# The last expert's rows placed on their tokens by matmuls, with its transposes inside the block before

**Trace summary.** How to read it: one execution, slowest core, us unless ns; L and a number is a source line. 1 busy time by engine, 2 the same in 40 slices (tenths; PEclk the granted TensorE clock), 3 DMA queues, 4 the chain that set the end, 5 groups by cost and what they waited for, 6 DMA issues and landing times.

```text
span 1518.2 us, 23043 instructions
## 1 busy us (share of the span) xinstructions
PE 1445.4 (95%) x6797; PEld 1005.8 (66%) x6797; DVE 1215.3 (80%) x1560; ACT 1035.7 (68%) x1337; POOL 288.2 (19%) x110
## 2 busy tenths in 40 slices
PE   6999999999998889999999999999999999999993
PEld 4998999989887655655565565556555555555551
DVE  4575455655654789999999999999999999999992
ACT  4563434434444587888888788788878887888772
POOL 3000000000000010110100010335343534344530
PEclk9999999999999899999999999999999999999996
DMA  9854555645545499999999999999999999999983
GB/s 207 228 155 125 138 139 139 167 119 188 193 166 186 196 401 397 419 421 420 420 416 420 419 416 421 421 419 421 412 421 417 420 412 418 421 421 419 420 353 116
DMA packets 172654, 486.86 MB, mean 321 GB/s; under 512 B 14048, under 2 KB 112416, under 8 KB 122288
## 3 DMA queue, kind: packets, MB, share of 16 engines
q1 hardware_dynamic: 168944, 478.52, 81.9%
q0 software_dynamic: 3376, 6.67, 2.3%
q10 hardware_dynamic: 288, 1.05, 0.2%
HBM read 477.80 MB, written 20.97 MB: 329 GB/s over the span
## 4 chain that ended last, share of the span: by engine, by line
PE 76%; DMA 13%; DVE 6%; issue 3%; ACT 1%; SPq 0%; DVEq 0%; ACTq 0%; POOLq 0%
PE bank L1936 13%; PE bank L1957 12%; DMA raw<-in_w_exp_gate_dram 10%; PE bank L1937 10%; PE bank L1669 7%; PE bank L1671 6%; PE bank L1670 6%; PE bank L1947 4%; DVE lo L436 3%; PE bank L1948 3%; PE bank L1881 2%; PE bank L1879 2%; PE bank L1880 2%; DMA raw<-in_w_exp_down_dram 2%; PE bank L1977 2%
## 5 line engine op out<-in xcount | busy, mean ns | idle before, releaser
L436 DVE TENSOR_TENSOR lo<-raw,hi 128x1024 fp32r<-128x1024 f32 x640 | 738.3, 1211 | 24.5 <-ACT hi L430 22.4
L430 ACT CAST hi<-raw 128x1024 fp32r<-128x1024 f32 x640 | 633.2, 1046 | 143.2 <-PE bank L1937 75.2
L1936 PE MATMUL bank<-hi,xs 128*128 128x512 f32 x1024 | 434.2, 424 | 24.6 <-DVE lo L436 24.6
L1937 PE MATMUL bank<-lo,xs 128*128 128x512 f32 x1024 | 405.4, 396 | 0.0
L394 DVE TENSOR_TENSOR lo<-raw,hi 128x1024 fp32r<-128x1024 f32 x130 | 158.5, 1224 | 187.2 <-ACT hi L386 187.0
L1936 PEld LDWEIGHTS bank<-hi,xs 128*128 128x128 f32 x1024 | 192.8, 188 | 156.4 <-DVE lo L436 116.2
L386 ACT CAST hi<-raw 128x1024 fp32r<-128x1024 f32 x130 | 135.7, 1048 | 180.2 <-PE bank L1671 141.3
L708 POOL DMA_INDIRECT token_sums<-yrow,idx x32 | 149.9, 4685 | 515.4 <-DVE yrow L1543 503.7
L1669 PE MATMUL bank<-uh,hi 128*128 128x272 f32 (+1 forms) x784 | 227.8, 291 | 2.9 <-DVE lo L394 2.9
L1957 PE MATMUL bank<-raw,hf 128*64 128x512 f32 x512 | 226.6, 595 | 0.0
L1670 PE MATMUL bank<-ul,hi 128*128 128x272 f32 (+1 forms) x784 | 224.6, 286 | 0.0
(11 more groups left out here) (314 smaller groups left out, 1185.8 us busy)
## 6 DMA issues: line engine op xcount, KB each, us to landing
raw<-in_w_exp_gate_dram SPq DMA_DIRECT2D x128, 1024.0 KB, 23.4
raw<-in_w_exp_up_dram SPq DMA_DIRECT2D x128, 1024.0 KB, 24.0
raw<-in_w_exp_down_dram SPq DMA_DIRECT2D x128, 1024.0 KB, 22.4
raw<-in_w_in_dram SPq DMA_DIRECT2D x48, 1024.0 KB, 6.2
raw<-in_w_out_dram SPq DMA_DIRECT2D x16, 1024.0 KB, 5.1
resid<-in_x_dram SPq DMA_DIRECT2D x1, 2048.0 KB, 9.0
resid<-in_x_dram POOLq DMA_DIRECT2D x1, 2048.0 KB, 11.0
out_dram<-res SPq DMA_DIRECT2D x4, 512.0 KB, 2.7
```

The lines of the kernel that those rows point to most:

```text
L430: act.copy(hi[(u.h0 + s) % SPLIT][:, :], raw[u.slot][:, s * HALF:(s + 1) * HALF]).then_inc(hi_ready, 1)
L436: dve.tensor_tensor(lo[(u.h0 + s) % SPLIT][:, :], raw[u.slot][:, s * HALF:(s + 1) * HALF], hi[(u.h0 + s) % SPLIT][:, :].bitcast(F32), ALU. ...
L1936: pe.matmul(bank[b][:, :], x, part(hi[g], i % 2, 512), start=(q == 0 and i == 0), stop=False)
L1937: ins = pe.matmul(bank[b][:, :], x, part(lo[g], i % 2, 512), start=False, stop=(q == 3 and i == 3))
```

**Old kernel.**

| | before |
|---|---|
| time, median of 3 | 1518.55 us (1517.97 to 1520.51) |
| the profiled execution, its time | 1520.03 us |
| the profiled execution, its span | 1518.2 us |
| TensorE matmul busy | 1445.4 us, 95% of the span |
| VectorE busy | 1215.3 us, 80% |
| ScalarE busy | 1035.7 us, 68% |
| mean DMA rate | 321 GB/s |

**Task.**

```python
def hier_moe(u, w_rg, b_rg, w_re, b_re, w_g, w_u, w_d):
    ...
    y = jnp.zeros((B * L, D), f32)
    for g in range(N_GROUPS):
        hg = jax.nn.silu(jnp.einsum('nd,edf->nef', xt, w_g[g])) * jnp.einsum('nd,edf->nef', xt, w_u[g])
        y = y + jnp.einsum('nef,efd->nd', hg * combine[:, g, :, None].astype(hg.dtype), w_d[g])
    return y.astype(u.dtype).reshape(B, L, D)
...
        h = h + hier_moe(u2, w_router_group[l], b_router_group[l], w_router_expert[l], b_router_expert[l],
                         w_exp_gate[l], w_exp_up[l], w_exp_down[l])
    out = _rmsnorm(h, norm_f_g)[:, N_META:]
```

**Change tried.** The last step is written out. On TensorE the loop runs to expert 30 only, and step 31 follows it with its down product of expert 30 opened: expert 31's h is transposed between the third and the fourth unit of it, together with a table of seats and tokens (`last_pick`, which gives `last_seats`). Down 31 waits for its banks one by one. The scatter of expert 31 in the last round is dropped. `total` is loaded once expert 30's scatter is in; then eight matmuls of `last_seats` by `yrow` put expert 31's rows on their tokens, and VectorE adds them to `total`. The squares run by column halves, and a Sqrt on a constant stands ahead of them.

```diff
--- before.py
+++ after.py
@@ -126,6 +126,7 @@
         count = keep("count", [P, CHUNK + 1])
         rowno = keep("rowno", [P, 1])
         g1 = keep("g1", [P, KD])
+        wr_at = keep.at
         wr = keep("wr", [P, KD, G + E])
         br = keep("br", [P, G + E])
         gbias = keep("gbias", [P, GH])
@@ -190,6 +191,10 @@
         gate_sb = gathered("gate_sb", [SLOTS, FE])
         up_sb = gathered("up_sb", [SLOTS, FE])
         sq_out = Area(keep.at + 4 * GR * L)("sq_out", [P, TT, 512])
+        in_wr = Area(wr_at)
+        last_pick = in_wr("last_pick", [P, TT, SLOTS])
+        last_seats = in_wr("last_seats", [SLOTS, TT, P])
+        assert in_wr.at <= wr_at + 4 * KD * (G + E)
         done = Area(keep.at)
         total = done("total", [P, TT, D])
         gfb = done("gfb", [P, D])
@@ -214,6 +219,7 @@
         window = ex("window", [P, E], U32)
         empty = ex("empty", [P, 1])
         nrounds = ex("nrounds", [P, 1], U32)
+        nmore = in_wr("nmore", [P, 1], U32)
         sq2 = ex("sq2", [P, TT, D // 512])
         routing_at = ex.at
         place = ex("place", [P, 2 * SEQ])
@@ -360,6 +366,11 @@
         idn_mm = sem("idn_mm")
         key_moved = sem("key_moved")
         stored = sem("stored")
+        last_picked = sem("last_picked")
+        last_t = sem("last_t")
+        last_ready = sem("last_ready")
+        last_rows = sem("last_rows")
+        total_ready = sem("total_ready")
 
 
 
@@ -496,6 +507,10 @@
         def gather_bank(k):
 
             return bank[(2, 3, 4, 5, 1)[k % 5]]
+
+        def last_bank(q, t):
+
+            return bank[((0, 1), (6, 2), (3, 4), (5, 7))[q][t]]
 
         def mix_hi(k):
             return gla_mix[:, k, 0:SEQ] if k < GH * VH else fox_mix[:, k - GH * VH, FK, 0:SEQ]
@@ -607,10 +622,12 @@
 
             sp.wait_ge(halves_used, X0 + ROUND_HALVES * n_rounds - 2 * SPLIT_DOWN)
             sp.dma_start(gfb[:, :], norm_f_g.rearrange("(a d) -> a d", a=1).broadcast_to([P, D])).then_inc(gains_in, 16)
-            sp.wait_ge(scattered, 16 * E * n_rounds)
-            for t in range(TT):
-                cols = slice(0, D // 2)
-                sp.dma_start(total[:, t, cols], sum_rows[:, t, cols]).then_inc(sums_in[2 * t], 16)
+            more_rounds = sp.value_load(nmore[0:1, 0:1], min_val=0, max_val=SEQ // SLOTS - 1)
+            sp.wait_ge(scattered, 16 * E * more_rounds + 16 * (E - 1))
+            for s in range(2):
+                for t in range(TT):
+                    cols = slice(s * D // 2, (s + 1) * D // 2)
+                    sp.dma_start(total[:, t, cols], sum_rows[:, t, cols]).then_inc(sums_in[2 * t + s], 16)
             out_rows = out[0].rearrange("(t p) d -> p t d", p=P)
             for t in range(TT):
                 for s in range(2):
@@ -711,11 +728,12 @@
                 pool.wait_ge(scattered, 16 * n + 16)
 
             with pool.Fori(0, n_rounds) as r:
+                with pool.If(r > 0):
+                    scatter(E * r - 1)
                 named(E * r, 0)
                 with pool.Fori(1, E) as e:
                     scatter(E * r + e - 1)
                     named(E * r + e, e)
-                scatter(E * r + E - 1)
 
 
         @block.scalar
@@ -988,6 +1006,7 @@
             n_rounds = act.value_load(nrounds[0:1, 0:1], min_val=1, max_val=SEQ // SLOTS)
             with act.Fori(0, n_rounds) as r:
                 with act.If(r > 0):
+                    act.wait_ge(y_ready, 4 * E * r)
                     hi_of(act, first_unit(0, r))
                     hi_of(act, first_unit(1, r))
                     act.wait_ge(window_next, r + 1)
@@ -1030,25 +1049,32 @@
                 with act.Fori(2, E) as e:
                     step(e, True)
                 n = E * r + E
-                act.wait_ge(halves_used, last_unit(0, r).h)
+                act.wait_ge(halves_used, last_unit(0, r).h - 2 * SPLIT_DOWN)
                 up_lo(n - 1)
-                for q in range(SPLIT_DOWN):
-                    hi_of(act, last_unit(q, r))
+                hi_of(act, last_unit(0, r))
+                act.wait_ge(h_t, n)
+                act.copy(hs[:, :, 0:SLOTS], bank[6][:, 0:SPLIT_DOWN * SLOTS]
+                         .rearrange("p (k s) -> p k s", s=SLOTS)).then_inc(hsh_ready, 1)
+                hi_of(act, last_unit(1, r))
                 result_lo(n - 2)
-                hidden_out(n - 1)
+                act.wait_ge(native_used, 2 * n - 2)
+                act.wait_ge(hsl_ready, n)
+                act.copy(hf[:, :, :].rearrange("p k s -> p (k s)"),
+                         bank[6][:, SPLIT_DOWN * SLOTS:FE // P * SLOTS]).then_inc(hf_ready, 1)
                 result_lo(n - 1)
-                act.wait_ge(y_ready, 4 * n)
-
-            act.wait_ge(scattered, 16 * E * n_rounds)
+
+            act.activation(sq2[:, 0, 3:4], ones[:, 0:1], ACT.Sqrt)
+
+            def total_squares(t, s):
+                cols = slice(s * D // 2, (s + 1) * D // 2)
+                act.wait_ge(total_ready, 2 * (2 * s + 1) + t + 1)
+                act.activation(res[:, t, cols], total[:, t, cols], ACT.Square,
+                               accum_out=sq2[:, t, s:s + 1]).then_inc(sums_ready, 1)
+
             for t in range(TT):
-                cols = slice(D // 2, D)
-                act.dma_start(total[:, t, cols], sum_rows[:, t, cols]).then_inc(sums_in[2 * t + 1], 16)
+                total_squares(t, 0)
             for t in range(TT):
-                for s in range(2):
-                    cols = slice(s * D // 2, (s + 1) * D // 2)
-                    act.wait_ge(sums_in[2 * t + s], 16)
-                    act.activation(res[:, t, cols], total[:, t, cols], ACT.Square,
-                                   accum_out=sq2[:, t, s:s + 1]).then_inc(sums_ready, 1)
+                total_squares(t, 1)
                 root(6 + t, stat2[:, t:t + 1], stat[:, 2 + t:3 + t])
 
 
@@ -1459,6 +1485,7 @@
             own(dve.tensor_reduce(esum[:, 18:19], bank[6][:, 2 * 64:2 * 64 + E], AX, ALU.max))
             own(dve.tensor_scalar(rounds[:, :], limit[:, :], esum[:, 18:19], None, ALU.is_lt))
             own(dve.tensor_reduce(esum[:, 19:20], rounds[:, :], AX, ALU.add))
+            own(dve.tensor_scalar(nmore[:, :], esum[:, 19:20], -1.0, None, ALU.add))
             dve.tensor_copy(nrounds[:, :], esum[:, 19:20]).then_inc(routed, 1)
             dve.wait_ge(routed, 1)
 
@@ -1610,12 +1637,22 @@
                 with dve.Fori(2, E) as e:
                     step(e, True)
                 n = E * r + E
+                for t in range(TT):
+                    ins = dve.tensor_scalar(last_pick[:, t, :].rearrange("p (b c) -> p b c", c=2),
+                                            count[:, 1:SLOTS + 1].rearrange("p (c b) -> p b c", c=2),
+                                            key[:, t, E - 1:E], None, ALU.is_equal)
+                ins.then_inc(last_picked, 1)
                 hidden(n - 1)
-                for q in range(SPLIT_DOWN):
-                    lo_of(dve, last_unit(q, r))
+                lo_of(dve, last_unit(0, r))
+                dve.wait_ge(hsh_ready, n)
+                dve.tensor_tensor(hs[:, :, SLOTS:2 * SLOTS], bank[6][:, 0:SPLIT_DOWN * SLOTS]
+                                  .rearrange("p (k s) -> p k s", s=SLOTS),
+                                  hs[:, :, 0:SLOTS].bitcast(F32), ALU.subtract).then_inc(hsl_ready, 1)
+                lo_of(dve, last_unit(1, r))
                 result(n - 2)
-                hidden_lo(n - 1)
-                result(n - 1)
+                dve.wait_ge(last_t, r + 1)
+                dve.tensor_copy(last_seats[:, :, :].rearrange("p t l -> p (t l)"),
+                                bank[7][0:SLOTS, P:P + TT * P]).then_inc(last_ready, 1)
                 dve.wait_ge(h_ready, n)
                 slots_rows(n + r, E)
 
@@ -1628,11 +1665,19 @@
                 dve.tensor_scalar(key[:, :, :], key[:, :, :], -float(SLOTS), None, ALU.add).then_inc(key_moved, 1)
                 dve.wait_ge(key_moved, r + 1)
                 picked(0)
-
+                result(n - 1)
+
+            for q in range(4):
+                for t in range(TT):
+                    cols = slice(512 * q, 512 * (q + 1))
+                    dve.wait_ge(last_rows, TT * q + t + 1)
+                    dve.wait_ge(sums_in[2 * t + q // 2], 16)
+                    dve.tensor_tensor(total[:, t, cols], last_bank(q, t)[:, :], total[:, t, cols],
+                                      ALU.add).then_inc(total_ready, 1)
 
             dve.wait_ge(gains_in, 16)
             for t in range(TT):
-                dve.wait_ge(sums_ready, 1 + 2 * (t + 1))
+                dve.wait_ge(sums_ready, 1 + TT + t + 1)
                 own(dve.tensor_tensor(stat2[:, 6 + t:7 + t], sq2[:, t, 0:1], sq2[:, t, 1:2], ALU.add))
                 mean_eps(stat2[:, t:t + 1], stat2[:, 6 + t:7 + t], D)
                 dve.wait_ge(root_out, 6 + t)
@@ -1938,10 +1983,12 @@
                     if i % 2 == 1:
                         ins.then_inc(halves_used, 1)
 
```

(43 more changed lines are left out.)

**Outcome.** The kernel needs nearly the same time, 0.43% less.

| | before | changed |
|---|---|---|
| time, median of 5 | 1518.55 us (1516.47 to 1520.51) | 1510.27 us (1508.99 to 1512.66) |
| ratio of the times, 95% interval | | 0.9957 (0.9944 to 0.9969) |
| the profiled execution's span | 1518.2 us | 1507.2 us |
| granted clock, mean of the span | 0.983 | 0.988 |

Faster, by about 0.4%. The ratio puts the gain at 6.5 us (4.7 to 8.5), the medians differ by 8.3 us, and the two profiled spans by 11.0.

The account below looks back on a forecast made before the run. The last 47 us were taken as bound by one chain passing from engine to engine. Savings of 0.85 + 2.4 + 1.3 + 2.7 = 7.3 us off 1518.55 gave 1511.2 us, range 1508.3 to 1514.8.

Parts of the forecast that it names:

- Expert 31 starts sooner: Before the last down product: with the transposes moved into expert 30, expert 31 starts at about 1481.0, 0.85 us sooner.
- The clock stays up: Split blocks of down 31: without the gap the clock stays up, they take about 4.2 us, and 2.4 us are saved.
- Memory against matmuls: After the last matmuls: scatter and reload, 9.8 us, give way to placing matmuls, addition and allowance, 8.5 us, saving 1.3.
- The load of the earlier sums hides: Reload of the token sums: waits only for expert 30's scatter, about 1487, and lands near 1492, hidden.
- Squares and norm: From sums to last product: three of four squares done behind matmuls, 1.28 us table load earlier; 9.6 to 6.9 us, saving 2.7.
- The way to the other side: Native blocks and placing matmuls: yrow waits and the straight-line step halve TensorE's clock, adding 7 and 7 us; 0.03 slower.

**Why the prediction was right, and the terms that missed.**

The forecast was 1511.2 us (1508.3 to 1514.8), a gain of 7.3, as a sum of four terms. Measured were 1510.27 us; the ratio of the times gives a gain of 6.5 us, 4.7 to 8.5, and in the profiled end of the kernel it is 8.23 us. The main cause is the end of the chain. With only the placing of expert 31's rows by matmuls and the norm's new order the kernel took 1512.16 us against 1517.16, and 4.68 us less in the trace: 2.06 where the matmuls stand in place of the trip through memory, 2.69 in squares and norm, and 0.07 lost ahead of them. The rest is TensorE's idle stretch ahead of expert 31's down product: with the moved transposes alone the kernel took 1515.16 us against 1517.16, and 2.98 us less in the trace.

- **Expert 31 starts sooner (0.85 us forecast, 1.09 measured).** The forecast had expert 31's transposes cost 1.5 us inside the down product of expert 30, with a wait of 0.8 us behind it. They cost 1.5 us (from the first native matmul there to the end of the last it is 8.6 us and not 7.08), and TensorE then waits 0.54 us for the first bank to be emptied.
- **The clock stays up (2.4 forecast, 2.38 measured).** Before, the granted clock was 0.88 in the gap of 3.1 us between the two experts' matmuls, of which TensorE was idle for 2.10, and 0.78 in the 13.9 us behind it, where it stood at 0.50 in most of the split blocks, with one matmul of 512 columns every 0.43 us. Changed, it was 1.00. That the idle time did this was shown by filling it: eight useless matmuls in the gap of the kernel before took the split blocks from 6.64 to 3.92 us, at a clock of 1.00. The time went from 1517.16 to 1514.77 us, which alone would not have shown it (ratio 0.9980 to 1.0000). The Trainium skill, page "TensorE: Matmul & The Clock Gate", Part 1: The HAM clock gate, says that "the default state is throttled, and activity releases the throttle"; by that rule useless matmuls should serve as well as useful ones, and this run agrees.
- **Memory against matmuls (1.3 forecast, 2.07 measured): the term that was mis-sized most.** From the end of expert 31's last matmuls to the full token sums, the indirect DMA that adds its rows in memory and the load of the sums took 9.8 us; eight placing matmuls and the last addition take 7.8 (1489.39 to 1497.17). The forecast had 8.5, with an allowance of 0.8 us for leaving the loop and reading a register. There is no such pause: the placing matmuls start at 1489.32, as the last matmul of the block before drains.
- **The load of the earlier sums hides (right).** It was issued at 1484.1 to 1485.4 us and landed 4.8 to 7.4 us later, and each addition waited for TensorE, never for it. It hid as well in the kernel in which expert 31 does not start sooner.
- **Squares and norm (2.7 forecast and measured, the reason half right).** Of 9.62 us 6.93 are left. The forecast named the 1.28 us table load as part of the saving; when the early Sqrt was taken out again, only 0.84 us came back, as the load runs partly beside VectorE's small operations. The other 1.85 us are put down to three of the four squares, which lie ahead of or beside the last additions (the third starts at 1496.35, the last addition at 1496.48). That this term came out to the tenth is in part luck.
- **The way to the other side (the clock falls in the native block, whose weights are used as they are, and in the placing block)** did not come: these blocks took 7.08 and 7.13 us at 1.00. With a wait of 0.54 us and none after it TensorE never paused long. Even the kernel whose clock fell at the start of expert 31's down product had it back at 1.00 for the placing matmuls. The forecast priced this way at about 1523 us, but 7 and 7 us on top of 1511.2 make about 1525.

The early Sqrt can be set beside the Trainium skill too, page "ScalarE: Activation LUTs", section What ACT_TABLE_LOAD costs: 1283 ns for the load and some 1380 ns of drain at each switch. The 1283 ns agree with this trace (1.28 us). The drain does not show: without the early Sqrt the root started 0.01 us behind the load. The measurement decides, and the whole price here was 0.84 us.

What the timing leaves open: the spans of the two profiled executions differed by 11.0 us, of which 2.8 lie ahead of this end of the kernel. The same stretch of expert steps took 919.7 us in the kernel before, 918.3 in the changed one and 917.8 in the kernel before with its gap filled, whose code there is that of the kernel before. Their origin was not looked for.

**What to carry to other kernels.**

A wait of 2 us of TensorE costs more than itself if the blocks behind it run at half clock: here 2.4 us on top. So small work that the next block needs (transposes, selections) belongs between two long blocks of the one before it. Where there is none, useless matmuls help nearly as much (2.65 us against 2.98 in the traces). The last unit of an accumulation through memory has nothing behind it that could hide its trip; adding it on chip lets the load of the earlier sums run under the last matmuls. Price this by the row of a like matmul (here 0.89 us for 512 columns of plain 4-byte data) against the trip in the chain of waits (9.8 us).

**What the runs showed of the hardware.**

- Eight 128-column matmuls of constants, 2.05 us of work, held the granted clock at 1.00 through a wait of TensorE in which it otherwise fell to half.
- Not every wait cost the clock: behind 0.54 and 1.24 us of idle TensorE it was still 1.00, behind 1.74 and 2.10 us, each right behind the small transposes, it was 0.50.
- The clock that had fallen was 0.50 in 4 us of busy matmuls (1482 to 1486) and 0.76 in the next 4; the native block behind the split ones took 7.08 us in every kernel.
- TensorE's sequencer read a register from SBUF between two matmul blocks, and no pause shows in them: the first block ends at 1489.39 and the second starts at 1489.32.
- A table load of ScalarE, 1.28 us, added 0.84 us where the root behind it had its own input 0.4 us later anyway.
